# Hybrid decoder layer: four-part x chunks, a third place for probabilities, paired feed-forward groups, another order in the tail

## The diff under test

1. **x.** A chunk is four DMAs of 512 KB with a semaphore each; there are four staging places: the two old ones, `lru_mixT` and `area_w` (both idle until later). `XSLOT` names for each chunk its place and the chunk whose `h` must be complete before it is loaded: none for chunks 0 to 3, chunks 0, 1, 2 for 4, 5, 6, chunk 4 for 7. A square waits for its part only; ones matmuls 0 to 3 wait for two squares; the k projection's first half for half of `h`. The planner takes 2.4 us for each part (before: 9.0 us for each chunk).
2. **Constants.** The gate weights (512 KB) are no longer loaded first; they are two weight pieces behind the x chunks on SP, and GpSimd casts them right after the first head's weights, ahead of `pool_rstd(0)`. The lambda vectors are a DMA of their own. TensorE runs 40 matmuls of 256 columns at the start, whose result is not used. SP no longer waits for `start` ahead of `sp_aug(0)`.
3. **Probabilities.** Three places `pt`: the exponential of pair p waits for PV of pair p-3.
4. **Feed-forward.** Two groups go up, and then one down sweep sums over both: 8 matmuls and one addition an output tile, 4 sweeps instead of 8. The weight pieces are reordered to match (up of both groups, down of both groups).
5. **Tail.** The norm of tile 2 leaves the planned part; the order by hand is up 0 of tile 0, transposes of unit 15, norm of tile 2, output projection of tile 3, up 0 of tile 1, norm of tile 3, up 0 of tile 2 and tile 3. The residual of token tile 3 is loaded behind the weights of up group 0.

```diff
+XSLOT = [(0, None), (1, None), (2, None), (3, None), (0, 0), (1, 1), (2, 2), (0, 4)]
+WARM = 40
@@ weight_pieces
-    out = [("wqk", 0, c, 384) for c in range(8)]
+    out = [("wqk", 0, c, 384) for c in range(8)] + [("wgate", c, 0, 512) for c in range(2)]
-    for fg in range(8):
-        out += [("wup", fg, c, 512) for c in range(8)]
-        out += [("wdn", fg, jh, 512) for jh in range(8)]
+    for pair in range(4):
+        out += [("wup", fg, c, 512) for fg in (2 * pair, 2 * pair + 1) for c in range(8)]
+        out += [("wdn", fg, jh, 512) for fg in (2 * pair, 2 * pair + 1) for jh in range(8)]
@@ plan
-        add(("x", c), [("h", c - 2, 3)] if c >= 2 else [], lead[c], 9.0, "DMA")
+        before = XSLOT[c][1]
         for q in range(4):
-            add(("sq", c, q), [("x", c)], lead[c])
+            add(("x", c, q), [("h", before, 3)] if before is not None else [], lead[c], X_US, "DMA")
+            add(("sq", c, q), [("x", c, q)], lead[c])
-            add(("exp", G // 2), [("S", G), ("PV", G - 4) if G >= 4 else None], G, 0.19 + 2 * (512 - col0) * 0.00083,
+            add(("exp", G // 2), [("S", G), ("PV", G - 6) if G >= 6 else None], G, 0.19 + 2 * (512 - col0) * 0.00083,
-        add(("rtE", I), [two("onesE", (I,), [("sqE", I, 3)], at), ("hm", I - 2, 3) if I >= 2 else None], at)
-        for q in range(4):
-            add(("hm", I, q), [("rtE", I)], at)
+        if I < 2:
+            add(("rtE", I), [two("onesE", (I,), [("sqE", I, 3)], at)], at)
+            for q in range(4):
+                add(("hm", I, q), [("rtE", I)], at)
@@ build_program
+        xst.append(lru_mixT[:].bitcast(F32).rearrange("p g t -> p (g t)").rearrange("p (c t) -> p c t", t=512))
+        xst.append(area_w[:].bitcast(F32).rearrange("p (c t) -> p c t", t=512))
-        pt = [sb(f"pt{i}", [128, 2, 512], BF) for i in range(2)]
+        pt = [sb(f"pt{i}", [128, 2, 512], BF) for i in range(3)]
@@ sp_x
-            if c >= 2:
-                e.wait_ge(S["h"], 4 * (c - 1))
-            e.dma_start(out=xst[c % 2], in_=xf_v[:, :, c * 512:(c + 1) * 512]).then_inc(S_x[c % 2], 16)
+            s, before = XSLOT[c]
+            if before is not None:
+                e.wait_ge(S["h"], 4 * (before + 1))
+            for q in range(4):
+                e.dma_start(out=xst[s][:, 2 * q:2 * q + 2, :],
+                            in_=xf_v[:, 2 * q:2 * q + 2, c * 512:(c + 1) * 512]).then_inc(S_x[s][q], 16)
@@ sp_program
+            e.dma_start(out=cb_sb[:], in_=cbf[:, :]).then_inc(S["constb"], 16)
             e.dma_start(out=pv[:], in_=pvec[:, :]).then_inc(S["const"], 16)
-            e.dma_start(out=cb_sb[:], in_=cbf[:, :]).then_inc(S["const"], 16)
-            e.dma_start(out=wgate_f, in_=wgate[:, :, :]).then_inc(S["const"], 16)
+            e.dma_start(out=lam_sb, in_=lamv.rearrange("p (a d) -> p a d", d=64)).then_inc(S["const"], 16)
             sp_x(e, 0)
             sp_weights(e, 0, 2)
             sp_x(e, 1)
             sp_weights(e, 3, 7)
-            e.wait_ge(S["start"], 3)
             sp_aug(e, 0)
...
             sp_x(e, 7)
+            sp_weights(e, *pieces_of("wgate"))
             sp_weights(e, *pieces_of("wu"))
...
+                if tt == 3:
+                    sp_weights(e, *pieces_of("wup", 0))
                 e.dma_start(out=x1T[:, :, tsl], in_=xo_v[:, :, tsl]).then_inc(S_x1[tt], 16)
@@ pool_weights, pool_program
+                if kind == "wu" and a == 0:
+                    e.wait_ge(S["h"], 16)
-                        e.wait_ge(S["down"], 32 * (a - 1))
+                        e.wait_ge(S["down"], 32 * (a // 2))
-            e.wait_ge(S["const"], 48)
-            e.tensor_copy(out=wgate_b[:], in_=wgate_f).then_inc(S["poolc"], 1)
             pool_weights(e, *pieces_of("wqk", 0))
+            pool_weights(e, *pieces_of("wgate"))
             pool_rstd(e, 0)
@@ pe_k, pe_ones
-                e.wait_ge(S["h"], 4 * (2 * (n % 4) + g + 1))
+                e.wait_ge(S["h"], 4 * (2 * (n % 4) + g) + 2)
-                e.wait_ge(S["sq"], 4 * (c + 1))
+                e.wait_ge(S["sq"], 4 * c + 2)
+            else:
+                e.wait_ge(S["sq"], 4 * c + 4)
@@ pe_program
+            for k in range(WARM):
+                e.matmul(P[6][:, 0:256], lhsT=ones_bf[:], rhs=cb_sb[:], start=True, stop=True)
             pe_work(e)
             e.wait_ge(S["hm"], 4)
             pe_up(e, 0, 0)
-            e.wait_ge(S["hm"], 8)
-            pe_up(e, 0, 1)
             pe_attT(e, 15)
+            for part in range(2):
+                pe_onesE(e, 2, part)
             for fc in range(8):
                 for part in range(2):
                     pe_o(e, 3, fc, part)
+            e.wait_ge(S["hm"], 8)
+            pe_up(e, 0, 1)
+            for part in range(2):
+                pe_onesE(e, 3, part)
             e.wait_ge(S["hm"], 12)
             pe_up(e, 0, 2)
-            for part in range(2):
-                pe_onesE(e, 3, part)
             e.wait_ge(S["hm"], 16)
             pe_up(e, 0, 3)
-            for fg in range(8):
-                s = fg % 2
-                if fg > 0:
-                    e.wait_ge(S["wcast"], pieces_of("wup", fg)[1] + 1)
-                    for tt in range(4):
-                        pe_up(e, fg, tt)
-                e.wait_ge(S["wcast"], pieces_of("wdn", fg)[1] + 1)
+            for pair in range(4):
+                for fg in (2 * pair, 2 * pair + 1):
+                    if fg > 0:
+                        e.wait_ge(S["wcast"], pieces_of("wup", fg)[1] + 1)
+                        for tt in range(4):
+                            pe_up(e, fg, tt)
+                e.wait_ge(S["wcast"], pieces_of("wdn", 2 * pair + 1)[1] + 1)
                 for tt in range(4):
-                        for j in range(4):
-                            i = e.matmul(P[4 + di % 4][:], lhsT=wdn_g[s][:, j, fc * 128:(fc + 1) * 128],
-                                         rhs=actT[s][:, j, tt * 512:(tt + 1) * 512], start=(j == 0), stop=(j == 3))
+                        for j in range(8):
+                            i = e.matmul(P[4 + di % 4][:], lhsT=wdn_g[j // 4][:, j % 4, fc * 128:(fc + 1) * 128],
+                                         rhs=actT[j // 4][:, j % 4, tt * 512:(tt + 1) * 512], start=(j == 0),
+                                         stop=(j == 7))
@@ act_exp, act_sq
-            if p >= 2:
-                e.wait_ge(S["pv"], 2 * p - 2)
+            if p >= 3:
+                e.wait_ge(S["pv"], 2 * p - 4)
-            if q == 0:
-                e.wait_ge(S_x[c % 2], 16 * (c // 2 + 1))
+            s = XSLOT[c][0]
+            e.wait_ge(S_x[s][q], 16 * sum(XSLOT[k][0] == s for k in range(c + 1)))
@@ act_program
             act_up(e, 0, 0)
-            act_up(e, 0, 1)
+            act_rtE(e, 2)
             for q in range(4):
                 act_sqE(e, 3, q)
+            act_up(e, 0, 1)
+            act_rtE(e, 3)
             act_up(e, 0, 2)
-            act_rtE(e, 3)
             act_up(e, 0, 3)
@@ dve_up, dve_program
-                if j == 0 and tt == 0 and fg >= 2:
-                    e.wait_ge(S["down"], 32 * (fg - 1))
+                if j == 0 and fg >= 2:
+                    e.wait_ge(S["down"], 32 * (fg // 2 - 1) + 8 * (tt + 1))
             dve_up(e, 0, 0)
-            dve_up(e, 0, 1)
             dve_attTev(e, 15)
+            for q in range(4):
+                dve_hm(e, 2, q)
             for fc in range(8):
                 dve_oadd(e, 3, fc)
-            dve_up(e, 0, 2)
+            dve_up(e, 0, 1)
             for q in range(4):
                 dve_hm(e, 3, q)
+            dve_up(e, 0, 2)
             dve_up(e, 0, 3)
```

More of the change, by code:

```diff
@@ L92 @@
 LAG = 0.25
+X_US = 2.4
 AHEAD = 16
@@ L142, in plan @@
             gone = None if n < 2 else ("S", end[n - 2]) if w[0] == "q" else ("PV", old) if old else None
-            done = two(w[0], w[1:], [("cast", h), ("h", 2 * I + g, 3), gone], at)
+            done = w + (1,)
+            add(w + (0,), [("cast", h), ("h", 2 * I + g, 1 if w[0] == "k" else 3), gone], at)
+            add(done, [w + (0,), ("h", 2 * I + g, 3)], at)
             if w[0] == "k":
@@ L293, in plan @@
             seen[item[0]].append(item)
-    for i, u in enumerate([("attT", 15)] + [("o", 3, fc) for fc in range(8)] + [("onesE", 3)]):
+    for i, u in enumerate([("attT", 15), ("onesE", 2)] + [("o", 3, fc) for fc in range(8)] + [("onesE", 3)]):
         b = i % 2
@@ L337, in build_program @@
         S = {n: es.enter_context(nc.semaphore("s_" + n)) for n in SEMS}
-        S_x = [es.enter_context(nc.semaphore(f"d_x{i}")) for i in range(2)]
+        S_x = [[es.enter_context(nc.semaphore(f"d_xs{i}_{q}")) for q in range(4)] for i in range(4)]
         S_w = [es.enter_context(nc.semaphore(f"d_w{i}")) for i in range(NWST)]
@@ L1334, in dve_program @@
                         di += 1
-                    if fg == 7 and tt > 0:
+                    if pair == 3 and tt > 0:
                         dve_y(e, tt - 1)
```

83 lines of the change are left out of this document (45 added, 38 removed).

## What the kernel has to compute

```python
h = rmsnorm(x, norm_mix_g);  q, k, v, lru_u, lru_g = split(h @ w_in)     # d_model 1024, 4096 tokens
A = diff_attention(q, k, v)      # 4 heads, 2 causal softmax maps a head, ALiBi, p0 - lam * p1, per-head rmsnorm
R = rg_lru(causal_conv4(lru_u), gates) * gelu(lru_g)                     # 512 channels, scan over all tokens
x = x + concat(A, R) @ w_out
x = x + square(relu(rmsnorm(x, norm_mlp_g) @ w_up)) @ w_down             # d_ff 4096
return rmsnorm(x, final_g)
```

## Baseline

| quantity | value |
|---|---|
| median time | 1273.12 us |
| time of the profiled execution | 1273.37 us |
| its span on core 0 | 1272.3 us |
| spans of the 8 cores | 1259.2 to 1272.3 us |
| TensorE, VectorE, ScalarE, GpSimd busy | 87%, 62%, 47%, 13% of the span |
| mean granted TensorE clock, core 0 | 0.942 of full speed |
| HBM read, written | 74.61 MB, 8.39 MB |

### Its profile

The page is one execution under the profiler, slowest core; times in us unless marked ns, Lnnn a source line. Parts: engine busy times, 40 slices in busy tenths (PEclk is TensorE's granted clock), DMA queues, the critical chain, the costliest instruction groups (busy, mean ns, idle before and its releaser), DMA issues.

```text
span 1272.3 us, 23200 instructions; the slowest of 8 cores (1259.2 to 1272.3 us)
## 1 busy us (share of the span) xinstructions
PE 1104.1 (87%) x7424; PEld 607.6 (48%) x7424; DVE 783.8 (62%) x1499; ACT 591.8 (47%) x766; POOL 160.1 (13%) x219
## 2 busy tenths in 40 slices
PE   1778979898889888888889988799999999999983
PEld 0445546465555555556665543344444444444431
DVE  1565566778767876866842435465564746556466
ACT  3446686657786667778555651302112020211242
POOL 2000340000020000010021102421111222110000
PEclk9788889898989999899999998899999999999987
DMA  7544230000010000010039302522222223210025
GB/s 202 158 138 135 68 93 1 2 2 21 2 33 2 2 21 2 1 33 2 2 102 285 105 1 66 154 91 87 67 67 67 69 90 97 78 42 1 1 67 199
DMA packets 45285, 84.51 MB, mean 66 GB/s; under 512 B 3696, under 2 KB 8048, under 8 KB 45168
## 3 DMA queue, kind: packets, MB, share of 16 engines
q1 hardware_dynamic: 45168, 83.01, 21.1%
HBM read 74.61 MB, written 8.39 MB: 65 GB/s over the span
## 4 chain that ended last, share of the span: by engine, by line
PE 65%; DVE 17%; issue 7%; ACT 6%; DMA 3%; POOL 1%; DVEq 1%; ACTq 0%; SPq 0%; POOLq 0%
PE PS L813 17%; PE P L862 17%; PE PS L635 6%; PE P L651 5%; PE P L664 4%; PE P L758 4%; DVE area_l L1165 3%; ACT pt L877 3%; PE P L690 3%; DMA area_l<-xf 2%; DVE area_l L1194 2%; PE P L703 2%; DVE hT L1288 2%; PE P L725 2%; PE P L676 1%
## 5 line engine op out<-in xcount | busy, mean ns | idle before, releaser
L877 ACT ACTIVATE pt<-PS 128x1024 bf16<-128x1024 f32 (+1 forms) x320 | 277.5, 895 | 150.0 <-PE P L651 147.5
L1007 ACT ACTIVATE QT<-PS 128x512 f32<-128x512 f32 x128 | 76.3, 597 | 349.5 <-PE PS L813 341.6
L635 PE MATMUL PS<-QT,KT 68*128 68x512 bf16 (+3 forms) x640 | 175.9, 363 | 52.0 <-ACT pt L877 49.6
L1332 DVE TENSOR_TENSOR hT<-P,hT 128x512 f32<-128x512 f32 x256 | 175.5, 690 | 41.1 <-DVE hT L1332 28.0
L651 PE MATMUL P<-Vr,pt 128*128 128x129 bf16 x2176 | 181.5, 227 | 9.7 <-DVE att L1075 4.9
L651 PEld LDWEIGHTS P<-Vr,pt 128*128 128x128 bf16 x2176 | 150.8, 101 | 59.2 <-issue 21.8
L862 PE MATMUL P<-lru_mixT,area_w 128*128 128x512 bf16 x512 | 115.6, 388 | 8.8 <-DVE hT L1332 8.8
L862 PE MATMUL P<-attn_mixT,Vr 128*128 128x512 bf16 x512 | 111.2, 379 | 0.0
L813 PE MATMUL PS<-area_l,area_w 128*128 128x512 bf16 x512 | 111.2, 379 | 0.0
L635 PEld LDWEIGHTS PS<-QT,KT 68*128 68x128 bf16 x640 | 54.5, 101 | 105.8 <-issue 79.9
L581 POOL TENSOR_TENSOR sm<-sm,mhalf 128x4 f32<-128x4 f32 x16 | 17.4, 1087 | 612.6 <-DVE sm L1089 612.6
(11 more groups left out here) (107 smaller groups left out, 1380.1 us busy)
## 6 DMA issues: line engine op xcount, KB each, us to landing
area_l<-xf SPq DMA_DIRECT2D x8, 2048.0 KB, 11.2
wst<-wup SPq DMA_DIRECT2D x64, 256.0 KB, 3.3
wst<-wdn SPq DMA_DIRECT2D x64, 256.0 KB, 3.1
hT<-xo SPq DMA_DIRECT2D x4, 2048.0 KB, 20.5
yT<-hT SPq DMA_DIRECT2D x16, 512.0 KB, 4.2
wst<-wqkv SPq DMA_DIRECT2D x32, 192.0 KB, 2.7
wst<-wout SPq DMA_DIRECT2D x16, 256.0 KB, 3.3
wst<-wu SPq DMA_DIRECT2D x8, 256.0 KB, 3.1
```

What stands on the lines that cost most here:

```text
L635: i = e.matmul(out[:, col0:512], lhsT=kT, rhs=QT[0:68, n % 2, m, col0:512], start=True, stop=not diag)
L877: e.activation(out=pt[p % 2][:, :, col0:512], in_=PS[p % 2][:, :, col0:512], func=AF.Exp).then_inc(S["exp"], 1)
L1007: e.activation(out=sqm[ui % 2], in_=P[ui % 4][:], func=AF.Square).then_inc(S["upsq"], 1)
L1332: e.tensor_tensor(out=x1T[:, fc, tsl], in0=P[4 + di % 4][:], in1=x1T[:, fc, tsl], op=ALU.add).then_inc(S["x2add"], 1)
```

## Measured

The edit saved 4.3% of the run time.

The changed kernel's median is 1237.13 us of 4 runs (1214.76 to 1281.29), beside 1272.08 for the kernel before on the same chip. The ratio to the kernel before is **0.957 [0.9523, 0.9616]** (95% interval), which is 55 us of 1272. The profiled execution took 1214.76 us, with a span of 1213.7 on core 4 (the others 1207.1 to 1211.6).

What follows compares the result with a forecast made beforehand. TensorE was taken to bound the feed-forward, so time could come only from lead-in, attention and recurrence, attention's tail and end: 12 + 17 + 13 + 10.4 = 52.4 us off 1273.37 gives 1221 us, range 1198 to 1252.

Steps and rivals of the forecast that it cites:

- Term A: Lead-in: x in parts and later gate weights end the stream's bound, minus 19 us, less 7 for a hold: minus 12.
- the hold behind the gate weights: Lead-in: unit 0's norm waits for the gate weights' casts, holding VectorE's later work 12 to 16 us.
- 7 us on the path: Lead-in: of the 12 to 16 us that VectorE's work is held, 7 us were put on the path.
- Term B: Attention: a third probability place removes 12 us of TensorE's waits for exponentials and 5 us of slow clock: minus 17.
- Term C: Tail of attention: the new order by hand cuts waits and half-clock matmuls, 65.7 to 52.6 us: minus 13.
- Term D: Last down sweep: two 4.4 us waits shrink to near 1.2 us and slow matmuls behind them go: minus 10.4.
- Edits at nothing: Halved feed-forward additions, reordered down pieces and tile 3's later residual were each expected to bring no time.
- PSUM as the real place: Rival in attention: scores wait for PSUM and ScalarE, so the third place brings 0: 1238 us, 14%.
- ScalarE's order turning: Rival in attention: with three places other ScalarE work is listed ahead of needed exponentials; slower, 1291 us at 70 us, 5%.
- The lead-in's rival: Lead-in: casts hold SP until 29 us and the hold behind the gate weights eats the rest: gain 0, 1233 us, 14%.
- More clock comes back: Rival: fewer waits return 20 of the 37 us of slow clock and the lead-in gains 19: 1200 us, 11%.
- 13/16: Feed-forward: TensorE granted only 13/16 of 2.4 GHz, 383 us would become 471 and the time 1309; 1%.

Runs made afterwards that it cites:

- experiment 8: Changed kernel with two probability places instead of three and a list that reckons with two: 1239.91 us, ratio 0.9727 to the kernel before.
- experiment 6: As experiment 5, with x chunks 6 and 7 issued ahead of `sp_aug(2)`, the bias rows of unit 2: lowest run 1198.09 us, ratio 0.9405 to the kernel before.
- experiment 5: Changed kernel with the power of unit 0 (`pool_rstd(0)`) ahead of the gate weights' casts on GpSimd: 1202.47 us, ratio 0.9443 to the kernel before.
- experiment 7: Changed kernel with third place, pairs and tail undone, so only x in parts, constants and the 40 matmuls are new: 1263.4 us, ratio 0.9906.
- experiment 2: Kernel before with the third probability place, but the planner still counts two, so all lists are as before: 1262.5 us, ratio 0.9917.
- experiment 1: Kernel before with the third probability place, the planner told of it, and the lambda vectors in their own DMA: 1245.26 us, ratio 0.9771.
- experiment 9: Changed kernel with VectorE's norm multiplications spread between additions at both seams, ones matmuls later, ScalarE's root earlier: 1204.03 us, ratio 0.9469 to the kernel before.
- experiment 11: Changed kernel without the 40 matmuls at the start: 1212.48 us, ratio 0.9528 to the kernel before.

## Afterwards

### Why the prediction was right, and where it wasn't

The forecast was 1221 us; the profiled execution took 1214.76 and the ratio puts the median at 1217. The parts by themselves bring 12 (lead-in) + 29 (third place) + 13 (pairs) + 11 (tail) = 65 us, together 55: the third place brings 20 with the others there (experiment 8) instead of 29. The last two parts are, within their intervals, what they are alone. That the sum is close is in part luck: the third place brought more than forecast, the tail less, and the lead-in's 12 us have other causes than the working gave.

- **Term A, 12 us: the size right, its parts not.** Alone it measured 12. Right were the 29 us for chunk 2 and the hold behind the gate weights, down to the engine that is idle (11.13 us, a little under the 12 to 16 forecast). Three steps failed. First, "from there the stream is continuous", with chunk 7 landed near 75: its wait for h of chunk 4 stood in the sum at 3 us, but VectorE completes that h only at 79.36, so chunk 7 left 14 us late and the gate weights were cast from 92.65. The working also left out `sp_aug(2)` ahead of chunk 6, but moving it doesn't bring chunk 7 forward (experiment 6). Second, "7 us on the path": all of the hold was on it, 12 to 16 us (experiment 5). Third, the place of the gain: with the new lead-in alone the 33rd exponential starts only 4 us earlier, and 8 us are gained behind it, in attention's stretch, where the term had none (experiment 7). That all this adds up to 12 is luck. Ahead of the hold there is a clear gain: the changed kernel starts its ninth exponential at 76.8 us, where before it was 88.5, in spite of the later first one (61.3 against 53.5).
- **Term B, 17 us: right in kind, too small.** It brought 29 us alone and 20 in the changed kernel. Attention's stretch as a whole is 25 us shorter: TensorE's idle time fell by 14 us, as much as its waits for exponentials did (40.9 to 26.5, forecast 29), where the term had 12, and 11 us more came as busy time at a higher clock, where it had 5. Not all of the 25 us is the third place's, since the lead-in's edits alone bring 8 there, while 9 us of the third place lie in the lead-in. The step that failed is the reading that only the removed waits count: experiment 2 shows that 18 of the 29 us come through the planner's order, which the working didn't price. The exponentials' wait for PV fell to 77.9, "far below 132.6", but is still the largest of theirs.
- **Term C, 13 us: 10.5 here, 11 alone.** Waits of 3.15 and 1.10 were forecast as 2.8 and 0.5. What the step left out lies behind the last exponential: the first 14 matmuls of up 0 of tile 0 run at half clock (1.86 to 1.91 us for four, from 720.40), which costs some 3 us.
- **Term D, 10.4 us: 10.7 here, 13 (7 to 18) alone.** Waits of 0.93 and 0.92, forecast 1.2. The matmuls behind both run at the full clock (1.02 us for four), as forecast.
- **Edits at nothing.** The halved additions brought nothing to be seen, and the weight pieces of a pair are never waited for in the feed-forward: TensorE is busy for 372 of 372 us. The 40 matmuls stood at nothing and may cost some 5 us. The matmuls of the feed-forward take 372/1725 = 0.216 us as before (383/1776), at a clock of 1.00 in both kernels. By the rule of the Trainium skill that the prediction cites (TensorE: Matmul & The Clock Gate, "A second HAM failure mode: psum-queue depth-cycling") the clock would oscillate as the banks change, and the sweeps would have gained; the trace disagrees.
- **Rivals.** PSUM as the real place fell with experiment 1. ScalarE's order turning fell with experiments 1 and 2: the list planned for three places is 18 us faster than the old one. (Its own number, 1291, lies within the 2% that the prediction counts as no change, so it should not have stood under "slower".) The lead-in's rival had the right mechanism (a hold that eats much of the gain) with the wrong sum: A is 7 to 16 us and not 0. "More clock comes back" came true in part, 11 us where its 20 were for that rival and the forecast had 5. The clock of 1.00 over 372 us of the profiled execution excludes 13/16 for it; that limit stands in the Trainium skill under TensorE: Matmul & The Clock Gate, "Seeing it yourself".

What stays open: how the planned order for three places raises TensorE's clock, how much of the 12 us of the lead-in alone would be there without its planned order, and why 8 of them come in attention's stretch.

### What to carry to other kernels

An in-order queue that is given a load or a cast ahead of a small operation holds whoever needs the small one: read what each queue is waiting for at that place, GpSimd and SP too; here one swapped pair of lines was worth 12 to 16 us, about a quarter of what the whole change brought. A term worked out for one stretch can be paid in another, so measure each part alone before calling its working right. Here a further buffer paid in full only when the planner that orders the work knew of it (11 us without, 29 with). At the two seams, operations of a finished tile did better between the additions of the next than ahead of them (13 us, experiment 9).

### What the runs showed of the hardware

The 40 matmuls at the start brought one step at 2.4 GHz and no more. After 2.76 us of idle time four matmuls still ran at the full clock (1.02 us), and after 4.83 us more the next four ran at half clock (1.86). The stretch of 30 to 60 us was granted 0.72 to 0.92 over the cores with them and 0.94 to 1.00 without (experiment 11); why it is lower with them, no run settles.
